# Hybrid decoder trunk on one core: the first chunk of x and the first weight pair loaded in two halves each, on two queues

## The chip, the core and the metric

The kernel runs on one core of one Trainium2 chip. The metric is the device time of one execution in microseconds (us), and a kernel's time is the median of several runs. Its engines are named as in the profile: PE (TensorE; PEld is its weight load), ACT (ScalarE), DVE (VectorE), POOL (GpSimd) and SP (SyncE, which here only issues DMAs). All of them run side by side and are tied together by semaphores alone.

## The reference

Two layers over x of 256 tokens by 2048 (T = 2 token tiles of 128), all in float32. Cut to what matters here:

```
for l in range(DEPTH):                       # DEPTH = 2
    h = rms_norm(x, attn_norm_w[l])
    proj = h @ w_in[l]                       # then attention and Mamba-2 mixer on proj
    ...
    x = x + concat([attn, ssm]) @ w_out[l]
    h = rms_norm(x, ffn_norm_w[l])
    x = x + (silu(h @ w_gate[l]) * (h @ w_up[l])) @ w_down[l]
```

The change touches only the start of the first layer: the load of x, its first norm and the first rows of `w_in[0]`.

## The kernel before

Weights come from HBM in pairs: a pair is two 128-row tiles by 512 columns (512 KB), and there are 368 pairs in a layer. One SP DMA per pair fills one of four slots of `raw` (`RING` = 4). For float32 accuracy at the PE's quick float32r rate, each weight and each activation is split in two: ACT casts `raw` to a high part (`split`, L864, tile `w_hi_s` for the first pairs), DVE subtracts to get the low part (`split_lo`, L1110, `w_lo_s`), and PE adds up three products: high by high, low by high, high by low. SP may load pair n + 4 into a slot once DVE has made the low part of pair n (semaphore `lo_split`).

x is loaded in four chunks of 512 columns (`load_x`, L291, tile `xr`), the first of them as SP's first DMA. PE turns a chunk (`turn_x`, `turned`, L540): eight 128 by 128 transposes into two PSUM banks, four per bank. ACT scales a turned bank by the norm weights into `h_hi` (`x_hi`, L872), DVE forms `h_lo` (`x_lo`, L1119). The norm weights come by a small DMA that ACT issues (L1000), are turned by PE and copied by ACT (L1005, `vecs`).

PE's program at the start is written out in this order: five warm-up products (`WARM`, L719), the turn of the norm weights, the turn of x's first chunk, four bridge products (`BRIDGE`, L726; the trace lists each float32 product as two rows), and the products of pair 0 (`first_products`, L531), in three sweeps of eight: `h_hi` by `w_hi_s`, `h_lo` by `w_hi_s`, `h_hi` by `w_lo_s`. Then come the turn of x's second chunk, the products of pairs 1 and 2 (L695), the turn of the third chunk, pair 3, and so on. Every engine works through its own list in order, so the place of a wait in the list decides what it holds up. The sweep over `h_hi` needs the first bank of the turned chunk and the cast of pair 0.

Of the kernel before, what the change touches and what calls it, by code (L numbers as in the profile page):

```python
# [26 lines left out]
P = 128  # L27
N = 512
# [5 lines left out]
RING = 4  # L34
# [6 lines left out]
def hybrid_decoder(nc, x, attn_norm_w, w_in, q_norm_w, k_norm_w, sinks, conv_w, conv_b, dt_bias, a_log,  # L41
# [36 lines left out]
    PAIRS = P_DOWN + DCH * DOWN  # L78
# [33 lines left out]
    with ctx:  # L112
# [3 lines left out]
        def sem(name):  # L116
            return ctx.enter_context(nc.semaphore(name))
# [7 lines left out]
        raw = sb("raw", [P, RING, 2, N], F32, 512)  # L125
# [7 lines left out]
        w_hi_s = nc.alloc_sbuf_tensor_at("w_hi_s", [P, RING, 2, N], F32R, offset=at_w + 64)  # L133
# [5 lines left out]
        xr = sb("xr", [P, T, D], F32, 128)  # L139
# [59 lines left out]
        sp = nc.alloc_sbuf_tensor_at("sp", [P, 6, T, HS], F32, offset=at_lo + FT * TILE)  # L199
# [32 lines left out]

        raw_landed = [sem(f"raw_landed{i}") for i in range(RING)]
        hi_split = sem("hi_split")
        lo_split = sem("lo_split")
        pair_used = sem("pair_used")
        act_evac = sem("act_evac")
# [2 lines left out]
        x_landed = [sem(f"x_landed{n}") for n in range(4)]  # L240
# [5 lines left out]
        xT_psum, h_hi_ready, h_lo_ready = sem("xT_psum"), sem("h_hi_ready"), sem("h_lo_ready")  # L246
# [40 lines left out]

        def load_x(eng, n):

            cols = slice(n * N, (n + 1) * N)  # L290
            eng.dma_start(xr[:, :, cols], x[0, :, cols].rearrange("(t p) d -> p t d", p=P)).then_inc(x_landed[n], 16)  # L291

        block = ctx.enter_context(nc.Block())


        @block.sync
        def _(sp):
            load_x(sp, 0)

            def load_pair(slot, pair, source):  # L300

                sp.wait_ge(lo_split, pair + 1)
                sp.dma_start(raw[:, slot, :, :], source.rearrange("o (k p) n -> p (o k) n", p=P)) \
                    .then_inc(raw_landed[slot], 16)

            def load_rows(layer):
                one = slice(layer, layer + 1)
                rows = [(V_FFN, ffn_norm_w, KT), (V_SSM, ssm_norm_w, 8), (V_CB, conv_b, 16)]
                if layer:
                    rows.append((V_ATTN, attn_norm_w, KT))  # L310
                for at, src, n in rows:
                    sp.dma_start(vrows[at:at + n, :], src[one, :].rearrange("o (r p) -> (o r) p", p=P)) \
                        .then_inc(rows_landed, 16)
                sp.dma_start(vrows[V_CW:V_CW + CONV_W * 16, :],
                             conv_w[one, :, :].rearrange("o w (r p) -> (o w r) p", p=P)).then_inc(rows_landed, 16)
                for at, src in ((V_Q, q_norm_w), (V_K, k_norm_w)):
                    sp.dma_start(vrows[at:at + 1, :].rearrange("o (w d) -> o w d", w=2),
                                 src[one, :].unsqueeze(1).broadcast_to([1, 2, HEAD])).then_inc(rows_landed, 16)

            def store(n):  # L320
                sp.wait_ge(down_added, (DEPTH - 1) * DCH + n + 1)
                sp.dma_start(out[0, :, n * N:(n + 1) * N].rearrange("(t p) d -> p t d", p=P),
                             xr[:, :, n * N:(n + 1) * N]).then_inc(stored, 16)

            def store_last(t):
                sp.wait_ge(down_added, DEPTH * DCH + t)
                sp.dma_start(out[0, t * P:(t + 1) * P, D - N:D], xr[:, t, D - N:D]).then_inc(stored, 16)

            def source(layer, p):
                one = slice(layer, layer + 1)  # L330
                if p < P_OUT:
                    w, r, col = w_in, 2 * (p % PPG), IN_COLS[p // PPG]
                elif p < P_FF:
                    w, r, col = w_out, OUT_ROWS[p % PPG], (p - P_OUT) // PPG * N
                elif p < P_DOWN:
                    c, q = (p - P_FF) // PER_FF, (p - P_FF) % PER_FF
                    w, r, col = (w_gate, w_up)[q // PPG], 2 * (q % PPG), c * N
                else:
                    n, q = (p - P_DOWN) // DOWN, (p - P_DOWN) % DOWN
                    w, r, col = w_down, 2 * q, n * N  # L340
                return w[one, r * P:(r + 2) * P, col:col + N]

            for layer in range(DEPTH):
                for p in range(PAIRS):
                    load_pair(p % RING, layer * PAIRS + p, source(layer, p))
                    if layer == 0 and p in (1, 3, 4):
                        load_x(sp, (1, 3, 4).index(p) + 1)
                    if layer == 0 and p == 5:
                        load_rows(0)
                    if layer + 1 < DEPTH and p == P_DOWN - PER_FF:  # L350
                        load_rows(layer + 1)
                    if layer == DEPTH - 1 and p >= P_DOWN + DOWN and (p - P_DOWN) % DOWN == 8:
                        store((p - P_DOWN) // DOWN - 1)
            for t in range(T):
                store_last(t)
            sp.wait_ge(stored, (DCH - 1 + T) * 16)
# [142 lines left out]
        def _(pe):  # L499
# [22 lines left out]
            def first_products(bank):  # L522

                for ready, value, h, w in ((h_hi_ready, 1, h_hi, w_hi_s), (h_lo_ready, 1, h_lo, w_hi_s),
                                           (lo_split, 1 + RING, h_hi, w_lo_s)):
                    if ready is h_hi_ready:
                        pe.wait_ge(hi_split, 1)
                    pe.wait_ge(ready, value)
                    for k in range(2):
                        for m in range(CT):  # L530
                            done = nc.tensor.matmul(ps[:, bank + m // 2, m % 2 * TOK:(m % 2 + 1) * TOK],  # L531
                                                    w[:, 0, k, m * P:(m + 1) * P], h[:, k, :],
                                                    start=(k == 0 and ready is h_hi_ready and m % 2 == 0), stop=False,
                                                    skip_group_check=True)
                done.then_inc(pair_used, 1)
# [13 lines left out]
            def turn_x(layer, norm, n):  # L549

                if norm == 1:
                    pe.wait_ge(mixed_added, layer * DCH + (n + 1))
                elif layer == 0:
                    pe.wait_ge(x_landed[n], 16)
                else:
                    pe.wait_ge(down_added, (layer - 1) * DCH + (n + 1))
                if n >= 2:
                    pe.wait_ge(h_lo_ready, layer * 16 + (norm * 8 + 2 * (n - 1)))
                turned(4 + 2 * (n % 2), chunk_tiles(lambda t: xr[:, t, n * N:(n + 1) * N]), xT_psum, 2)
# [160 lines left out]
            for layer in range(DEPTH):  # L720
# [7 lines left out]
                for g in range(G_IN):  # L728
# [8 lines left out]
                    for q in range(PPG):  # L737
                        p = g * PPG + q
# [42 lines left out]
                for n in range(DCH):  # L781
# [4 lines left out]
                    for q, r in enumerate(OUT_ROWS):  # L786
                        p = P_OUT + n * PPG + q
# [66 lines left out]
        def _(act):  # L854
            own = Steps(act, act_step)

            def split(pair):

                slot = pair % RING
                act.wait_ge(raw_landed[slot], 16 * (pair // RING + 1))  # L860
                p = pair % PAIRS
                reaches_next = p < RING - 1 or P_FF <= p < P_FF + RING - 1
                act.wait_ge(pair_used, pair + (2 if reaches_next else 1))
                nc.scalar.copy(split_buffers(p)[0][:, slot, :, :], raw[:, slot, :, :]).then_inc(hi_split, 1)  # L864
# [15 lines left out]
            def squares(layer, out_, src, total, last=False):  # L880
                ins = nc.scalar.activation(out_, src, ACT.Square, accum_out=total)
                if last:
                    ins.then_inc(x_squares, 1)
                else:
                    own.done(ins)

            def x_square(layer, i):

                t, half = i // 2, i % 2
                for n in (2 * half, 2 * half + 1):  # L890
                    act.wait_ge(x_landed[n], 16)
                squares(layer, stage[:, 0].rearrange("p t n -> p (t n)"), xr[:, t, half * 2 * N:(half + 1) * 2 * N],
                        ssx[:, t, half:half + 1], i == 3)

# [99 lines left out]
            def ff_high(layer, c):  # L994
# [4 lines left out]

            act.dma_start(vrows[V_ATTN:V_ATTN + KT, :], attn_norm_w[0:1, :].rearrange("o (r p) -> (o r) p", p=P)) \  # L1000
                .then_inc(first_rows, 16)
            act.wait_ge(ident_ready, 1)
            nc.scalar.activation(dtx[:, 0, :], ident[:, 0:HS], ACT.Silu)
            act.wait_ge(vec_psum, 1)
            nc.scalar.copy(vecs[:, V_ATTN:V_ATTN + KT], ps[:, 6, 0:KT]).then_inc(first_vecs, 1)  # L1005
            act.wait_ge(first_vecs, 1)
            x_hi(0, 0, 0, (0,))
            split(0)
            x_hi(0, 0, 0, (1,))
            split(1)  # L1010
            x_hi(0, 0, 1, (0,))
# [2 lines left out]
            for layer in range(DEPTH):  # L1014
                base = layer * PAIRS
                for p in range(PAIRS):
# [76 lines left out]
                    if layer + 1 < DEPTH and p > P_DOWN + DOWN:  # L1093
                        n, q = (p - P_DOWN) // DOWN - 1, (p - P_DOWN) % DOWN
# [348 lines left out]
```

## Time and profile before

| | |
|---|---|
| time, 3 runs | 2139.39 us median (2137.52 to 2139.66) |
| span of the profiled execution | 2136.7 us |
| PE busy in it | 2127.8 us |
| PE's first product | 2.19 us after the span's start |
| first turn of x | 5.59 us |
| first product of pair 0 | 8.91 us |

The profile is of one more execution, of which the span is the only time listed. The span runs from the first to the last recorded instruction; the median is 2.7 us above it, the quickest run 0.8 us. An engine's busy time against the span says how close the kernel is to being held by that engine alone, and the chain of work that ended last says which instructions set the end.

### The profile page before, as it was taken

The numbers are of one execution on the slowest core, as the hardware profiler recorded it, in microseconds if no ns is written. First come the engines' busy times: TensorE is split into PE (matmuls) and PEld (weight loads), VectorE is DVE, ScalarE is ACT, GpSimd is POOL, SyncE is SP. The second block draws the span as 40 slices with busy tenths as digits, with TensorE's granted clock in tenths as the row PEclk, the third lists the DMA queues.
The fourth block names the chain that finished last, engine by engine and source line by source line (L and its number), as shares of the span: only waits on it lengthen the run. The fifth ranks groups of instructions, "written<-read, shape, count | busy, mean of one in ns | idle before, by whom it ended". The sixth has DMA issues, their size and how long they took to land.

```text
span 2136.7 us, 34343 instructions
## 1 busy us (share of the span) xinstructions
PE 2127.8 (100%) x14793; PEld 1951.6 (91%) x14793; DVE 1235.7 (58%) x1464; ACT 990.8 (46%) x1269; POOL 114.1 (5%) x153
## 2 busy tenths in 40 slices
PE   9999999999999999999999999999999999999999
PEld 9988789999999999888899877899999999998887
DVE  5877865555555555444468778555555555554443
ACT  5545754444444444444445557544444444443332
POOL 2023100000000000000000222000000000000000
PEclk9999999999999999999999999999999999999999
DMA  7654356666666666665656544566666666666664
GB/s 221 179 167 137 127 186 190 192 193 193 197 193 193 197 192 194 190 194 190 191 159 189 160 132 134 190 186 191 194 196 191 196 195 192 196 194 202 205 197 139
DMA packets 203287, 392.76 MB, mean 184 GB/s; under 512 B 12240, under 2 KB 12608, under 8 KB 203136
## 3 DMA queue, kind: packets, MB, share of 16 engines
q1 hardware_dynamic: 202752, 390.24, 60.6%
q8 instruction: 116, 1.90, 0.4%
q0 software_dynamic: 352, 0.33, 0.2%
q14 instruction: 35, 0.29, 0.0%
q10 hardware_dynamic: 32, 0.01, 0.0%
HBM read 388.43 MB, written 2.10 MB: 183 GB/s over the span
## 4 chain that ended last, share of the span: by engine, by line
PE 95%; DVE 2%; ACT 1%; POOL 1%; issue 0%; DMA 0%; DVEq 0%; ACTq 0%
PE ps L695 52%; PE ps L506 39%; PE ps L540 2%; DVE acc L1216 1%; PE ps L675 1%; PE ps L624 0%; PE ps L574 0%; DVE w_lo L1110 0%; POOL acc L438 0%; PE ps L656 0%; PE ps L655 0%; POOL rq L419 0%; DVE w_lo_s L1110 0%; DMA xr<-in_x_dram 0%; DVE sc L1269 0%
## 5 line engine op out<-in xcount | busy, mean ns | idle before, releaser
L695 PE MATMUL ps<-h_hi,w_hi_s 128*128 128x256 f32 x3320 | 920.7, 277 | 0.0
L695 PE MATMUL ps<-h_hi,w_lo_s 128*128 128x256 f32 x3320 | 918.6, 277 | 0.0
L695 PE MATMUL ps<-h_lo,w_hi_s 128*128 128x256 f32 x3320 | 918.6, 277 | 0.0
L1110 DVE TENSOR_TENSOR w_lo_s<-raw,w_hi_s 128x1024 fp32r<-128x1024 f32 x416 | 510.3, 1229 | 474.7 <-ACT w_hi_s L864 474.0
L864 ACT CAST w_hi_s<-raw 128x1024 fp32r<-128x1024 f32 x416 | 436.3, 1050 | 589.1 <-PE ps L695 564.2
L695 PEld LDWEIGHTS ps<-h_hi,w_hi_s 128*128 128x128 f32 x3320 | 624.7, 188 | 0.3 <-issue 0.2
L695 PEld LDWEIGHTS ps<-h_lo,w_hi_s 128*128 128x128 f32 x3320 | 623.5, 188 | 0.1
L695 PEld LDWEIGHTS ps<-h_hi,w_lo_s 128*128 128x128 f32 x3320 | 623.4, 188 | 0.0
L1110 DVE TENSOR_TENSOR w_lo<-raw,w_hi 128x1024 fp32r<-128x1024 f32 x320 | 397.1, 1245 | 315.6 <-ACT w_hi L864 315.3
L864 ACT CAST w_hi<-raw 128x1024 fp32r<-128x1024 f32 x320 | 335.6, 1049 | 359.9 <-PE ps L506 340.0
L506 PE MATMUL ps<-w_hi,f_hi 128*128 128x512 f32 x956 | 296.2, 391 | 0.0
L506 PE MATMUL ps<-w_hi,f_lo 128*128 128x512 f32 x956 | 294.7, 389 | 0.0
L506 PE MATMUL ps<-w_lo,f_hi 128*128 128x512 f32 x956 | 294.3, 389 | 0.0
L506 PEld LDWEIGHTS ps<-w_hi,f_lo 128*128 128x128 f32 x956 | 179.4, 188 | 37.6
L506 PEld LDWEIGHTS ps<-w_lo,f_hi 128*128 128x128 f32 x956 | 179.4, 188 | 37.5
L506 PEld LDWEIGHTS ps<-w_hi,f_hi 128*128 128x128 f32 x956 | 177.8, 188 | 35.9 <-issue 0.3
L506 PE MATMUL ps<-w_hi,h_hi 128*128 128x512 f32 x320 | 106.1, 412 | 0.0
L506 PE MATMUL ps<-w_hi,h_lo 128*128 128x512 f32 x320 | 99.5, 392 | 0.0
L506 PE MATMUL ps<-w_lo,h_hi 128*128 128x512 f32 x320 | 98.9, 390 | 0.0
L506 PEld LDWEIGHTS ps<-w_hi,h_lo 128*128 128x128 f32 x320 | 60.1, 188 | 13.5
L506 PEld LDWEIGHTS ps<-w_lo,h_hi 128*128 128x128 f32 x320 | 60.1, 188 | 13.5
L506 PEld LDWEIGHTS ps<-w_hi,h_hi 128*128 128x128 f32 x320 | 56.4, 189 | 13.9 <-issue 4.6
(203 smaller groups left out, 988.9 us busy)
## 6 DMA issues: line engine op xcount, KB each, us to landing
raw<-in_w_gate_dram SPq DMA_DIRECT2D x176, 512.0 KB, 3.7
raw<-in_w_up_dram SPq DMA_DIRECT2D x176, 512.0 KB, 3.7
raw<-in_w_down_dram SPq DMA_DIRECT2D x176, 512.0 KB, 4.6
raw<-in_w_in_dram SPq DMA_DIRECT2D x144, 512.0 KB, 3.6
raw<-in_w_out_dram SPq DMA_DIRECT2D x64, 512.0 KB, 4.5
xr<-in_x_dram SPq DMA_DIRECT2D x4, 512.0 KB, 8.5
out_dram<-xr SPq DMA_DIRECT2D x3, 512.0 KB, 6.7
out_dram<-xr SPq DMA_DIRECT2D x2, 256.0 KB, 2.4
```

Source lines behind the costliest of these rows:

```text
L506: done = nc.tensor.matmul(ps[:, bank + t, :], lhs[:, rows + k, t * P:(t + 1) * P], w[:, slot, k, :], start=(first and k == 0 and w is w_hi ...
L540: done = nc.tensor.transpose(ps[0:src.shape[1], bank + at // N, at % N:at % N + src.shape[0]], src, ident[0:src.shape[0], 0:src.shape[0]])
L675: last = nc.tensor.matmul(ps[half * HEAD:(half + 1) * HEAD, 4, keys * P:TOK], vtok[:, keys, j, :], pT[:, half, keys * TOK:TOK + keys * P], ...
L695: done = nc.tensor.matmul(ps[:, bank + m // 2, m % 2 * TOK:(m % 2 + 1) * TOK], w[:, slot, k, m * P:(m + 1) * P], h[:, rows + k, :], start= ...
L864: nc.scalar.copy(split_buffers(p)[0][:, slot, :, :], raw[:, slot, :, :]).then_inc(hi_split, 1)
L1110: v_.tensor_tensor(lo[:, slot, :, :], raw[:, slot, :, :], hi[:, slot, :, :].bitcast(F32), ALU.subtract).then_inc(lo_split, 1)
L1216: ins = v_.scalar_tensor_tensor(acc[:, m, s:TOK], u[:, 0:TOK - s], tap(CONV_W - 1 - s), acc[:, m, s:TOK], ALU.mult, ALU.add)
```

## The change

`load_x` now loads chunk 0 as two DMAs of 256 columns each (256 KB), with the semaphores `x_first` and `x_landed[0]`, and ACT issues them, behind its norm-weight DMA; they were one DMA at the head of SP's list. Pair 0 is loaded by SP as two DMAs of one 128-row tile each (256 KB), with `raw_first` and `raw_landed[0]`. PE turns the first four tiles of chunk 0 behind `x_first`, and the other four behind `x_landed[0]`. ACT casts pair 0 in two instructions of 512 columns, and the first sweep of PE's products waits for the first of them before its first four products and for the second before the other four. ACT's sum of squares waits for both halves of x.

```diff
         def load_x(eng, n):
 
-            cols = slice(n * N, (n + 1) * N)
-            eng.dma_start(xr[:, :, cols], x[0, :, cols].rearrange("(t p) d -> p t d", p=P)).then_inc(x_landed[n], 16)
+            parts = 2 if n == 0 else 1
+            for i in range(parts):
+                cols = slice(n * N + i * N // parts, n * N + (i + 1) * N // parts)
+                eng.dma_start(xr[:, :, cols], x[0, :, cols].rearrange("(t p) d -> p t d", p=P)) \
+                    .then_inc(x_landed[n] if i == parts - 1 else x_first, 16)
...
         def _(sp):
-            load_x(sp, 0)
...
-                    load_pair(p % RING, layer * PAIRS + p, source(layer, p))
+                    if layer * PAIRS + p == 0:
+                        for k in range(2):
+                            sp.dma_start(raw[:, 0, k, :], source(0, 0)[0, k * P:(k + 1) * P, :]) \
+                                .then_inc((raw_first, raw_landed[0])[k], 16)
+                    else:
+                        load_pair(p % RING, layer * PAIRS + p, source(layer, p))
...
-                    if ready is h_hi_ready:
-                        pe.wait_ge(hi_split, 1)
                     pe.wait_ge(ready, value)
                     for k in range(2):
+                        if ready is h_hi_ready:
+                            pe.wait_ge((first_half, hi_split)[k], 1)
                         for m in range(CT):
...
+                elif layer == 0 and n == 0:
+                    halves = chunk_tiles(lambda t: xr[:, t, 0:N])
+                    for i in range(2):
+                        pe.wait_ge((x_first, x_landed[0])[i], 16)
+                        turned(4 + i, [(at - i * N, src) for at, src in halves[4 * i:4 * i + 4]], xT_psum)
+                    return
                 elif layer == 0:
                     pe.wait_ge(x_landed[n], 16)
...
             act.dma_start(vrows[V_ATTN:V_ATTN + KT, :], attn_norm_w[0:1, :].rearrange("o (r p) -> (o r) p", p=P)) \
                 .then_inc(first_rows, 16)
+            load_x(act, 0)
...
             x_hi(0, 0, 0, (0,))
-            split(0)
+            for k in range(2):
+                act.wait_ge((raw_first, raw_landed[0])[k], 16)
+                nc.scalar.copy(w_hi_s[:, 0, k, :], raw[:, 0, k, :]).then_inc((first_half, hi_split)[k], 1)
             x_hi(0, 0, 0, (1,))
```

SP's list at the very start of the program, before the change (`xr` is x in its chunks, `raw` the ring of weight pairs):

```order
L291 DMA xr<-in_x_dram 128x2x512
L303 DMA raw<-in_w_in_dram 128x2x512 [waits lo_split] x2
L291 DMA xr<-in_x_dram 128x2x512
L303 DMA raw<-in_w_in_dram 128x2x512 [waits lo_split] x2
L291 DMA xr<-in_x_dram 128x2x512
```

and with the change:

```order
L351 DMA raw<-in_w_in_dram 128x512 x2
L307 DMA raw<-in_w_in_dram 128x2x512 [waits lo_split]
L295 DMA xr<-in_x_dram 128x2x512
L307 DMA raw<-in_w_in_dram 128x2x512 [waits lo_split] x2
L295 DMA xr<-in_x_dram 128x2x512
```

Chunk 0 of x has left SP's list, and pair 0 stands at its head as two DMAs. ACT's list at the start, before:

```order
L1000 DMA vrows<-in_attn_norm_w_dram 16x128
L1003 ACT_TABLE_LOAD
L1003 ACTIVATE dtx<-ident 128x16 [waits ident_ready]
L1005 COPY vecs<-ps 128x16 [waits vec_psum]
L872 ACTIVATE h_hi<-ps,vecs 128x256 [waits xT_psum,first_vecs]
L872 ACTIVATE h_hi<-ps,vecs 128x256
L864 CAST w_hi_s<-raw 128x1024 [waits pair_used,raw_landed0]
L872 ACTIVATE h_hi<-ps,vecs 128x256 [waits xT_psum]
```

and with the change (`dtx` is only a target for the first activation):

```order
L1017 DMA vrows<-in_attn_norm_w_dram 16x128
L295 DMA xr<-in_x_dram 128x2x256 x2
L1021 ACT_TABLE_LOAD
L1021 ACTIVATE dtx<-ident 128x16 [waits ident_ready]
L1023 COPY vecs<-ps 128x16 [waits vec_psum]
L887 ACTIVATE h_hi<-ps,vecs 128x256 [waits xT_psum,first_vecs]
L887 ACTIVATE h_hi<-ps,vecs 128x256
L1028 CAST w_hi_s<-raw 128x512 [waits raw_first]
L1028 CAST w_hi_s<-raw 128x512 [waits raw_landed0]
L887 ACTIVATE h_hi<-ps,vecs 128x256 [waits xT_psum]
```

Two DMA issues now stand ahead of ACT's table load, and one cast has become two. PE's list at the turn of chunk 0, before (`ident` by `xr` is the turn, `ident` alone the bridge):

```order
L540 MATMUL ps<-ident,vrows 128x16 [waits first_rows]
L540 MATMUL ps<-ident,xr 128x128 [waits x_landed0]
L540 MATMUL ps<-ident,xr 128x128 x7
L726 MATMUL ps<-ident 128x128 x4
L531 MATMUL ps<-h_hi,w_hi_s 128x256 [waits h_hi_ready,hi_split]
L531 MATMUL ps<-h_hi,w_hi_s 128x256 x7
```

and with the change:

```order
L549 MATMUL ps<-ident,vrows 128x16 [waits first_rows]
L549 MATMUL ps<-ident,xr 128x128 [waits x_first]
L549 MATMUL ps<-ident,xr 128x128 x3
L549 MATMUL ps<-ident,xr 128x128 [waits x_landed0]
L549 MATMUL ps<-ident,xr 128x128 x3
L741 MATMUL ps<-ident 128x128 x4
L540 MATMUL ps<-h_hi,w_hi_s 128x256 [waits first_half,h_hi_ready]
L540 MATMUL ps<-h_hi,w_hi_s 128x256 x3
L540 MATMUL ps<-h_hi,w_hi_s 128x256 [waits hi_split]
L540 MATMUL ps<-h_hi,w_hi_s 128x256 x3
```

The same instructions stand in the same order; the turn and the first sweep each have a wait in their middle, and the bridge still comes behind the whole turn.

## Rows read from the trace of the kernel before

**Rows 1.** The page's parts on busy time and on the chain that ended last.
```profile
PE 2127.8 (100%) x14793; PEld 1951.6 (91%) x14793; DVE 1235.7 (58%) x1464; ACT 990.8 (46%) x1269; POOL 114.1 (5%) x153
PE 95%; DVE 2%; ACT 1%; POOL 1%; issue 0%; DMA 0%; DVEq 0%; ACTq 0%
```

**Rows 2.** PE's waits in the whole span: us in total, times, longest us.
```profile
PE ps L719 <- POOL numbers L375: 2.2, 1, 2.2
PE ps L540 <- ACT acc L931: 1.3, 2, 0.7
PE ps L540 <- DMA xr<-in_x_dram: 0.7, 1, 0.7
PE ps L540 <- POOL acc L438: 0.7, 2, 0.3
```

**Rows 3.** The chain that ended last, first 30 us: start us, us, what.
```profile
0.81 4.74 DMA xr<-in_x_dram
...
5.59 1.97 PE ps L540 x8
7.56 1.71 PE ps L726 x8
9.26 3.60 PE ps L531 x24
12.87 0.87 PE ps L540 x8
...
20.38 5.66 PE ps L695 x48
```

**Rows 4.** Timeline, first 21 us: start us, us, engine, line, operation, [idle before <- releaser].
```profile
0.80 0.46 ACTq L1000 DMA_DIRECT2D vrows<-in_attn_norm_w_dram  x1
0.81 0.44 SPq L291 DMA_DIRECT2D xr<-in_x_dram  x1
1.29 1.28 ACT L1003 ACT_TABLE_LOAD   x1 [1.29 <-PEq L1432]
...
4.62 0.28 PE L540 MATMUL ps<-ident,vrows 16*128 16x16 f32 x1
4.94 0.17 ACT L1005 COPY vecs<-ps 128x16 f32<-128x16 f32 x1 [2.15 <-PE ps L540]
...
6.80 0.84 ACT L872 ACTIVATE h_hi<-ps,vecs 128x256 fp32r<-128x256 f32 x2 [1.69 <-PE ps L540]
...
7.53 1.04 ACT L864 CAST w_hi_s<-raw 128x1024 fp32r<-128x1024 f32 x1
...
8.91 2.05 PE L531 MATMUL ps<-h_hi,w_hi_s 128*128 128x256 f32 x8
...
10.77 1.19 PE L531 MATMUL ps<-h_lo,w_hi_s 128*128 128x256 f32 x8
...
11.79 1.08 PE L531 MATMUL ps<-h_hi,w_lo_s 128*128 128x256 f32 x8
...
19.11 1.23 DVE L1110 TENSOR_TENSOR w_lo_s<-raw,w_hi_s 128x1024 fp32r<-128x1024 f32 x1 [0.81 <-ACT w_hi_s L864]
```

**Rows 5.** DMA, first 20 us: GB/s in 40 slices of half a us.
```profile
GB/s 0 0 0 33 121 283 164 277 311 320 373 393 418 414 406 397 393 393 389 385 406 389 418 401 136 68 117 244 330 381 416 402 365 254 193 274 382 388 347 366
```

**Rows 6.** DMA issues of 1 to 2 us: count, KB each, us to landing.
```profile
xr<-in_x_dram SPq DMA_DIRECT2D x1, 512.0 KB, 4.7
vrows<-in_attn_norm_w_dram ACTq DMA_DIRECT2D x1, 8.0 KB, 3.6
```

**Rows 7.** DMA queues, 2 to 3 us: packets, MB, share of 16 engines.
```profile
q1 hardware_dynamic: 95, 0.19, 83.6%
q10 hardware_dynamic: 26, 0.01, 3.0%
```

**Rows 8.** The page's DMA totals of the whole span.
```profile
DMA packets 203287, 392.76 MB, mean 184 GB/s; under 512 B 12240, under 2 KB 12608, under 8 KB 203136
```

**Rows 9.** Windows: us, each engine's busy (x count), PEclk, DMA share, GB/s.
```profile
8.00:10.00 2.00, 2.00 (x11) 2.00 (x11) 1.94 (x4) 2.00 (x4) 2.00 (x5) 1.00 1.04 390
```

More of the change, by code:

```diff
@@ L234, in hybrid_decoder @@
         hi_split = sem("hi_split")
+        first_half = sem("first_half")
+        x_first, raw_first = sem("x_first"), sem("raw_first")
         lo_split = sem("lo_split")
@@ L891, in x_square @@
                     act.wait_ge(x_landed[n], 16)
+                    if n == 0:
+                        act.wait_ge(x_first, 16)
                 squares(layer, stage[:, 0].rearrange("p t n -> p (t n)"), xr[:, t, half * 2 * N:(half + 1) * 2 * N],
```

## The prediction

> **What bounds the kernel now.** I read the page first: PE is busy for 2127.8 of 2136.7 us, and the chain that ended last is 95% PE [rows 1]. PE's waits come next, and they are few: 2.2 us before its first product, 0.7 us for x's first chunk, and 2.0 us in four waits of both layers for ACT and POOL [rows 2]. So nothing done to another engine counts unless it moves PE's start or opens a hole in PE's list. The third view, the chain over the first 30 us, shows where PE's list really starts: x's first DMA from 0.81 to 5.54 us, then eight turn rows (1.97), eight bridge rows (1.71), 24 products of pair 0 (3.60), the next turn (0.87), pair 1, all without a gap [rows 3]. The reader is to see two things. PE is fed by x, not by the weights: the cast of pair 0 ends at 7.53 + 1.04 = 8.57 us, before the bridge is through at 9.26. And everything behind 5.59 us is PE work in a row, so the end moves by what the end of the turn of chunk 0 moves.
>
> Two later places could swallow or add to such a shift. Pair 4's low part, the first that waits for a late DMA, is ready at 19.11 + 1.23 = 20.34 us [rows 4]; 48 product rows (pairs 3 and 4) begin at 20.38 [rows 3], so pair 4's half of them begins 2.83 us later, at 23.2, and has 2.9 us of slack. Between 42 and 60 us and around 140 us the chain goes through ACT, DVE and POOL, but that work hangs on PE's own results, so it moves along.
>
> **The time to beat.** PE's list allows x to come earlier only a little: the turn of the norm weights ends at 4.62 + 0.28 = 4.90, the turn of x starts at 5.59 [rows 4]. The gain is at most 0.69 us, whatever the halves do, because the first pair's products stand behind the bridge and the whole turn.
>
> **x's two halves.** Before, x is the first thing that the DMA engines carry. Adding up the slices (GB/s times 0.5 us): 0.22 MB by 3.0 us, 0.44 by 4.0, 0.75 by 5.0, 0.94 by 5.5, 1.14 by 6.0, 1.55 by 7.0, 1.76 by 7.5 [rows 5]. x's 0.524 MB are thus through at about 4.27 us, and PE sees them at 5.54, 1.27 later. Now x is issued by ACT behind the norm weights, at about 0.80 + 0.46 = 1.26 and, an issue later, 1.72 us [rows 4], not at 0.81, and SP's queue holds pair 0, pair 1 and chunk 1 in its place from 0.81 on. How is a second queue served beside a full first one? The trace has one case: the norm weights, 8 KB on ACT's queue, took 3.6 us to land against 4.7 for the 512 KB beside them [rows 6], and between 2 and 3 us, 26 of ACT's packets went between 95 of SP's [rows 7]. The engines alternate, and a small transfer gains little by being small.
>
> So I take x's packets as starting at about 2.7 us (the norm weights' issue leads their packets of the 2 to 3 us window by 1.2 us or more, and x is issued 0.46 later), with 0.13 MB already moved for SP. From there the share decides. It has two bounds:
> - equal bytes: half 1 is through when 0.13 + 0.52 = 0.66 MB have moved, at 4.7 us, half 2 at 0.13 + 1.05 = 1.18 MB, 6.1 us. With the 1.27 us: landed at 6.0 and 7.4.
> - equal packets: the page's 392.76 MB in 203287 packets are 1.93 KB each [rows 8], one row of a 512-column tile; a row of half a chunk is 1 KB. x then gets one byte in three: half 1 at 0.92 MB, 5.45 us, half 2 at 1.70 MB, 7.4 us. Landed at 6.7 and 8.65.
>
> The turn of the second half ends PE's turn, half of 1.97 us later: 8.4 us by equal bytes, 9.6 by equal packets, against 7.56 before. That is +0.8 to +2.1 us. I take the middle, **+1.5 us**: packets are what the queues' row counts, which speaks for the upper bound, but the slow slices from 2 to 4 us (121 to 283 GB/s against about 400 later) leave room for a second queue to be carried beside the first, which speaks for the lower.
>
> The Trainium skill (DMA: Bandwidth & Descriptors, Rules for kernel authors) speaks against this part: spreading transfers over SP and ACT does not help bandwidth, because all queues run on the same 16 engines and interleave. The same page (Queues, rings and completion order) has each engine go round the queues packet by packet. The trace agrees in that 26 and 95 packets are mixed [rows 7]. By the page, taken as one packet each in turn, the sum would be the upper bound.
>
> **Pair 0 in halves.** Its casts: a 128x16 copy takes 0.17 us and the 128x1024 cast 1.04 [rows 4], so a half takes about 0.17 + 0.87/2 = 0.61, two 1.21: 0.17 us more on ACT. ACT forms the first `h_hi` some 1.21 us behind the turn's start as before (5.59 to 6.80), now at 7.2 to 7.9, ends it 0.84 later, and has the casts done by 9.3 to 10.0. The products start behind the bridge, at 7.4 + 0.98 + 1.71 = 10.1 or 8.65 + 2.69 = 11.3. So neither half of the cast holds PE, nothing is gained by having the first half earlier, and the 0.17 us is hidden by the bridge with over 0.8 us to spare. Without that cover it would cost up to 0.17. Queued behind the casts are the second `h_hi` bank and pair 1's cast; pair 1's products begin 4.48 us behind the start of pair 0's (3.60 + 0.87), which covers both. DVE's low part of pair 0 (1.23 us) then ends at 10.5 to 11.2 and is needed only by the third sweep, over 3 us later. It also frees the slot for pair 4, whose load is issued 0.7 to 1.3 us later than at present; that comes out of the 2.9 us of slack above.
>
> **The two issues on ACT.** They take 2 x 0.46 us and push the table load from 1.29 to about 2.2; it ends at 3.5, and the small activation behind it before 4.0. ACT next needs to act at 4.94 [rows 4]: no cost. SP loses one issue of 0.44 us and gains one. Later DMAs see the same bytes ahead of them.
>
> **PE's clock.** PE's products run at two rates, a factor of two apart like the clock's two levels: the first sweep starts at 8.91 and the second at 10.77, 0.23 us a product (1.2 GHz); the third starts at 11.79 and ends at 12.87 with the chain's 24 products, some 0.12 us each (2.4 GHz) [rows 3, 4]. The profile's granted clock reads 1.00 in this stretch all the same [rows 9], so I go by the products. The rate rose at about 10.7 us, some 3 us behind the start of the bridge. In my sum the rise moves with the bridge, at no cost. That it comes later is a rival.
>
> Sum: turn of chunk 0 +1.5, casts 0, issues 0, clock 0: +1.5 us. Against the profiled span: 2136.7 + 1.5 = 2138.2; the runs' median stands 2.7 above that span, so 2139.39 + 1.5 = **2140.9 us**.
>
> **Rivals.**
> 1. The halves do what their form suggests. ACT's queue is carried quickly, half 1 is there by 4.9 us and half 2 before the first half is turned. PE's turn starts up to 0.69 us earlier: 2138.7 to 2139.4. For it: the norm weights landed at 0.80 + 3.6 = 4.4, so ACT's queue is not starved. Against it: those were 8 KB, and half 1 alone is 32 times as much. It decides from the point where half 2 lands before 6.57 (7.56 less the 0.98 of its turn). Chance 0.25.
> 2. The clock rises late. Now PE idles from 4.9 to 6.0 or later and again between the halves, and the rise of before came behind unbroken work. If it comes only after pair 0 and the second turn, 16 products cost 0.115 us more each and the 8 turn rows (1.97 - 0.87): 1.8 + 1.1 = 2.9 us. With 1.5 that is +4.4, 2143.8 us, slower by 0.2%. A rise one or two sweeps late gives 2141.8 to 2142.8 and belongs with the forecast's range. Chance of the full price 0.08.
> 3. The shift is hidden: half 2 lands within a few tenths of 6.57, or a later wait swallows it. 2139.4. Against it: the chain is PE without a gap. Chance 0.05.
>
> The forecast, late by 0.8 to 2.1 us with the clock's rise moved along or a little more, has 0.62.
>
> **Range.** 0.2% is 4.3 us, about what a measurement of this kernel can tell from no change; the three runs alone spread over 2.1 us. Rival 1's best, 2138.7, and the clock at its worst, 2143.8, are the outer cases; with a us for the run's own spread below, and the last part of rival 2 left out, 2137.8 to 2143.2. The forecast's own is 2140.2 to 2142.8. Almost every case lies within 0.2%: faster 0.02 (no mechanism, chance alone), slower 0.08 (rival 2), same 0.90.
>
> **What would show it.** The first row of PE's turn of chunk 0 starts at 6.0 to 6.7 us; there is a second wait of PE for x's DMA, of some 0.4 to 1 us, between the two groups of four; x's halves take 4.7 us or more from issue to landing; the first product of pair 0 starts at 9.7 to 11.0 instead of 8.91, straight behind the bridge, with no wait for the casts; pair 4 still arrives in time. The prediction is wrong if the turn starts at or before 5.6 us, if PE waits for the casts, or if the clock's rise moves by much more than the bridge.

## The result and the profile after

The changed kernel took 2142.11 us (median of 21 runs, 2141.07 to 2142.68), the kernel before beside it 2138.84 (2137.49 to 2139.80): a ratio of 1.0014, 95% interval 1.0008 to 1.0019. It is slower by 3.3 us, clear of its own noise and below 0.2% (4.3 us). The forecast's sign and range held; the size, +1.5 us, was a little under half of what came.

The page of the changed kernel, part on busy time:

```profile
PE 2129.1 (99%) x14793; PEld 1952.5 (91%) x14793; DVE 1235.6 (58%) x1464; ACT 990.8 (46%) x1270; POOL 114.2 (5%) x153
```

The span is 2140.1 us against 2136.7, and PE is busy for only 1.3 us more [rows 1]: most of the difference is waiting. The chain that ended last, at its start (start us, us, what), answers to [rows 3]:

```profile
0.80 0.42 ACTq L1017
...
1.25 0.44 ACTq L295
...
1.72 6.89 DMA xr<-in_x_dram
...
8.66 1.12 PE ps L549 x4
9.78 1.71 PE ps L741 x8
11.48 3.72 PE ps L540 x24
15.20 0.87 PE ps L549 x8
16.07 2.73 PE ps L710 x24
```

The chain still starts with x, but with its second half: issued at 1.72, landed at 8.61 us. PE's turn ends at 9.78 instead of 7.56, 2.22 us later, and everything behind it is the same chain moved along. The timeline of the same stretch, against [rows 4]:

```profile
5.77 1.11 PE L549 MATMUL ps<-ident,xr 128*128 128x128 f32 x4 [0.86 <-DMA xr<-in_x_dram]
6.99 0.84 ACT L887 ACTIVATE h_hi<-ps,vecs 128x256 fp32r<-128x256 f32 x2 [1.86 <-PE ps L549]
7.72 1.14 ACT L1028 CAST w_hi_s<-raw 128x512 fp32r<-128x512 f32 x2
...
8.66 1.12 PE L549 MATMUL ps<-ident,xr 128*128 128x128 f32 x4 [1.78 <-DMA xr<-in_x_dram]
...
11.14 2.06 PE L540 MATMUL ps<-h_hi,w_hi_s 128*128 128x256 f32 x8
12.99 1.30 PE L540 MATMUL ps<-h_lo,w_hi_s 128*128 128x256 f32 x8
14.13 1.07 PE L540 MATMUL ps<-h_hi,w_lo_s 128*128 128x256 f32 x8
```

The first half is there at 5.73, no earlier than the whole chunk before (5.55). PE turns four tiles, then waits 1.78 us for the other half. The two half casts are done at 8.86, 2.3 us before the first product could use them. PE's waits for x have grown from 0.7 us [rows 2] to 2.6:

```profile
PE ps L549 <- DMA xr<-in_x_dram: 2.6, 2, 1.8
```

The DMA queues say whose turn it was. Packets, MB and share of the engines, from 4 to 5 us and then from 5 to 6 us (q10 is ACT's queue, q1 SP's):

```profile
q10 hardware_dynamic: 224, 0.22, 66.6%
q1 hardware_dynamic: 72, 0.12, 34.9%
```
```profile
q1 hardware_dynamic: 151, 0.31, 81.0%
q10 hardware_dynamic: 77, 0.07, 21.4%
```

From 4 to 5 us ACT's queue carries the first half of x at nearly twice SP's bytes. From 5 to 6 it has the second half, beside pair 1, and gets a fifth of their time. A steady share by packets or by bytes, on which the forecast was built, gives no such turn from one us to the next.

### The profile page after: what moved, and what is told of

Its sections match the earlier page's. It is cut to its first block, busy times and chain, and to the rows that moved or that the text cites. A ratio compares the mean times of both kernels' runs of the same rounds, so it can differ in the third digit from the quotient of the medians.

```text
span 2140.1 us, 34345 instructions
## 1 busy us (share of the span) xinstructions
PE 2129.1 (99%) x14793; PEld 1952.5 (91%) x14793; DVE 1235.6 (58%) x1464; ACT 990.8 (46%) x1270; POOL 114.2 (5%) x153
## 4 chain that ended last, share of the span: by engine, by line
PE 95%; DVE 2%; ACT 1%; POOL 1%; issue 0%; DMA 0%; ACTq 0%; DVEq 0%
PE ps L710 52%; PE ps L515 39%; PE ps L549 2%; DVE acc L1236 1%; PE ps L690 1%; PE ps L639 0%; PE ps L589 0%; DMA xr<-in_x_dram 0%; DVE w_lo L1130 0%; POOL acc L447 0%; PE ps L671 0%; PE ps L670 0%; POOL rq L428 0%; DVE w_lo_s L1130 0%; DVE sc L1289 0%
## 5 line engine op out<-in xcount | busy, mean ns | idle before, releaser
L515 PEld LDWEIGHTS ps<-w_hi,h_lo 128*128 128x128 f32 x320 | 60.0, 188 | 13.4
L515 PEld LDWEIGHTS ps<-w_lo,h_hi 128*128 128x128 f32 x320 | 60.1, 188 | 13.4
```

Of the source, the lines that this page charges most:

```text
L515: done = nc.tensor.matmul(ps[:, bank + t, :], lhs[:, rows + k, t * P:(t + 1) * P], w[:, slot, k, :], start=(first and k == 0 and w is w_hi ...
```

## The experiments

Every one is a whole kernel. The times are medians of 11 runs, each beside 15 or 33 runs of the kernel before on the same chip. Their intervals are about 0.0009 on either side, 1.9 us, so single times are read with care and the start is read from each profile. The ratio and its interval weigh all runs and can differ a little from the ratio of the two medians. The before of the first four experiments, of the next four and of the last come from three chips (2139.06, 2138.32, 2137.80), so a kernel is compared with the before in its own row and not with the times of other rows:

| kernel | x's last part lands | first product of pair 0 | first of pair 1 | time | before | ratio |
|---|---|---|---|---|---|---|
| before (profiles 1, 2) | 5.55, 5.68 | 8.91, 9.04 | 13.50, 13.35 | | | |
| changed (profiles 1, 2) | 8.61, 8.90 | 11.14, 11.42 | 15.83, 16.72 | | | |
| x's halves first on SP | about 5.0 | 8.17 | 11.79 | 2137.62 | 2139.06 | 0.9994 (0.9985 to 1.0002) |
| x whole on ACT | 6.31 | 9.69 | 13.68 | 2139.68 | 2139.06 | 1.0004 (0.9995 to 1.0013) |
| pair 0's halves only | 5.73 | 9.10 | 13.08 | 2139.18 | 2139.06 | 0.9999 (0.9990 to 1.0008) |
| x by token tile on ACT | 8.43 | 11.81 | 15.43 | 2141.45 | 2139.06 | 1.0011 (1.0002 to 1.0020) |
| SP holds pair 1 back | about 5.9 | 8.62 | 13.53 | 2139.19 | 2138.32 | 1.0007 (0.9998 to 1.0015) |
| x's halves on ACT, pair whole | 8.74 | 11.25 | 16.22 | 2141.10 | 2138.32 | 1.0012 (1.0003 to 1.0021) |
| x's halves on SP, pair whole | about 5.0 | 9.13 | 12.82 | 2137.53 | 2138.32 | 0.9996 (0.9987 to 1.0005) |
| short bridge | about 5.0 | 7.54 | 11.24 | 2137.02 | 2138.32 | 0.9995 (0.9986 to 1.0004) |
| x's halves first on ACT | 5.97 | 7.40 | 11.10 | 2136.97 | 2137.80 | 0.9999 (0.9990 to 1.0008) |

**x's halves first on SP.** The same halves, on one queue, ahead of the weights.

```diff
         def _(sp):
+            load_x(sp, 0)
...
                 .then_inc(first_rows, 16)
-            load_x(act, 0)
```

> The changed kernel, but x's two halves are issued by SP at the head of its list, ahead of pair 0's two halves; ACT issues only the norm weights. Theory S (the second half is late because ACT's queue shares the DMA engines with SP's full queue): with nothing ahead of it x lands as before or earlier, half 1 at 4.6 to 5.2 us, half 2 by 5.8, so pair 0's products start at 8.3 to 8.9 us after the span's start and the time is 2138.2 to 2138.8, about 0 to 0.7 us below the kernel before. Theory P (rows of 1 KB instead of 2 KB are what makes x slow, in any queue): half 2 lands at 7 us or later, products start at 9.7 or later, 2140 to 2141. Theory C (the casts and waits by halves hold PE): products start late although both halves are there, 2140 or more.

Timeline of this kernel:

```profile
4.84 1.97 PE L550 MATMUL ps<-ident,xr 128*128 128x128 f32 x8
...
8.17 1.18 PE L541 MATMUL ps<-h_hi,w_hi_s 128*128 128x256 f32 x8
```

PE starts its turn at 4.84, straight behind the turn of the norm weights, and has no hole in it. This is the 0.7 us that the change was at most worth, and splitting x is what gives it. Theories P and C fell: rows of 1 KB are not slow here, and the casts hold nothing. The time is 1.4 us below before, with an interval that just includes no change.

**x whole on ACT.** The kernel before with x's first chunk moved to ACT's list.

```diff
         def _(sp):
-            load_x(sp, 0)
...
                 .then_inc(first_rows, 16)
+            load_x(act, 0)
```

> The kernel before with one edit: x's first chunk, whole, is issued by ACT behind the norm weights instead of by SP at its head. No halves anywhere. Theory S: its 2 KB rows alternate with SP's 2 KB rows, so x lands at about 7.2 to 7.8 us instead of 5.5 and all eight turns come behind that; products start 1.7 to 2.2 us later than before, 2140.6 to 2141.2. Theory P: only the later issue counts (0.45 us), x lands at about 6.0, products start at 9.4, 2139.3.

It landed at 6.31 us, between the two theories. The chain, and the queues from 4 to 5 us:

```profile
1.22 5.09 DMA xr<-in_x_dram
...
6.36 1.97 PE ps L539 x8
```
```profile
q10 hardware_dynamic: 150, 0.31, 93.0%
q1 hardware_dynamic: 26, 0.02, 7.2%
```

For a whole us ACT's queue had the engines almost to itself, though SP had pair 1 and chunk 1 issued. x whole, on the same queue, was 2.3 us sooner than x's second half in the changed kernel. Moving x to ACT's queue costs under 0.8 us at the start; the loss needs the split as well.

**Pair 0's halves only.** x whole and first on SP, pair 0 in two DMAs, two casts, two waits (the `load_x` and `turn_x` edits undone, and x's load back on SP).

```diff
-            parts = 2 if n == 0 else 1
+            parts = 1
...
-                        pe.wait_ge((x_first, x_landed[0])[i], 16)
+                        pe.wait_ge(x_landed[0], 16)
```

> The kernel before with pair 0 alone in halves: two DMAs of 256 KB, two casts, two waits in the first sweep; x whole and first on SP. Theories S and P: nothing changes, products start at 8.9 us, the time is that of before within 0.3 us. Theory C: products start later than 8.9, the time is higher by 0.5 us or more.

No effect: products at 9.10 us straight behind the bridge, 2139.18 against 2139.06. Theory C is out.

**x by token tile on ACT.** Rows of 2 KB instead of 1 KB, in two DMAs as before; PE waits for both of them before its first turn.

```diff
+                for t in range(T):
+                    eng.dma_start(xr[:, t, cols], x[0, t * P:(t + 1) * P, cols]) \
+                        .then_inc((x_first, x_landed[0])[t], 16)
```

> The changed kernel, but chunk 0's two DMAs on ACT's queue are its two token tiles (rows of 2 KB as before) instead of its two column halves (rows of 1 KB). The turn of either bank needs both, so PE waits for both first. If the queues take turns packet by packet whatever a packet holds, x's second DMA lands clearly earlier than the 8.6 us of the changed kernel, at 7.2 to 7.6 us; products then start at 7.4 + 1.97 + 1.71, about 11.1, and the time is within 0.3 us of the changed kernel. If the queues share by bytes, it still lands at about 8.6, products start at 12.3 and the time is 1 us above the changed kernel.

The second DMA landed at 8.43 us:

```profile
1.72 6.71 DMA xr<-in_x_dram
...
8.56 1.94 PE ps L552 x8
```

So the packet-by-packet share, the forecast's upper bound, had the right landing (8.65) for a wrong reason: with packets twice as large it should have been 1 us sooner. The Trainium skill (DMA: Bandwidth & Descriptors, Queues, rings and completion order) has each engine go round the queues packet by packet. The changed kernel's packets of 5 to 6 us are mixed, but 77 to 151 and not one for one, and the 150 to 26 packets with x whole on ACT fit it less. The time did not come out 1 us above the changed kernel, though PE's turn ended 0.7 us later. In the profiled execution the products ran at the full rate almost from their first one, 2.74 us for 24 instead of 3.72.

**SP holds pair 1 back.** The changed kernel; SP waits for x before pair 1.

```diff
                                 .then_inc((raw_first, raw_landed[0])[k], 16)
+                        sp.wait_ge(x_landed[0], 16)
```

> The changed kernel, but SP waits for x's second half to land before it issues pair 1 and everything behind it; only pair 0 (512 KB) stands beside x. Theory S (the second half is late because SP's later loads, above all pair 1, are served beside it): half 2 lands at 6.0 to 6.8 us instead of 8.6, the turn ends at 7.6 or before, pair 0's products start at 9.0 to 9.5. What pairs 1 to 4 and chunk 1 then lose may come back as waits of PE: the time is 2139 to 2141. Rival L (the late issue and a second completion of its own on ACT's queue cost the time, whatever SP does): half 2 still lands at 8 or later, time at 2142 or above.

The chain of this kernel:

```profile
1.25 3.99 DMA xr<-in_x_dram
...
5.29 1.97 PE ps L550 x8
7.26 1.71 PE ps L742 x8
8.96 3.93 PE ps L541 x24
```

With SP silent, both halves came in time for one unbroken turn, 0.3 us sooner than before the change. Rival L fell: ACT's queue is not slow in itself, pair 1 and chunk 1 beside the second half are what delays it. ACT's cast of pair 4 then began at 19.56 us instead of 18.03, the third chunk's `h_hi` and `h_lo` came behind it, PE waited 0.3 us for that `h_lo`, and the time is 0.9 us above before, not clear of noise.

**x's halves on ACT, pair 0 whole.** The pair's part of the change undone.

```diff
-            for k in range(2):
-                act.wait_ge((raw_first, raw_landed[0])[k], 16)
-                nc.scalar.copy(w_hi_s[:, 0, k, :], raw[:, 0, k, :]).then_inc((first_half, hi_split)[k], 1)
+            split(0)
```

> The changed kernel with pair 0 whole again (one DMA, one cast, one wait); x's halves stay on ACT's queue. Theory S: half 2 is as late as in the changed kernel, 8 to 8.7 us, and the time within 0.5 us of it, 2141.6 to 2142.6. Rival C (the pair's halves are part of the loss, by two issues of SP ahead of pair 1 or by the casts): half 2 lands by 7.5 and the time falls by 1 us or more.

Half 2 at 8.74 us, 2141.10 against 2138.32, +2.8 us: the late landing is there without the pair's halves, and so is the loss, as far as these intervals tell (the changed kernel lost 3.3).

**x's halves on SP, pair 0 whole.** The same edit on the first experiment, with the load made whole too.

```diff
-                    if layer * PAIRS + p == 0:
-                        for k in range(2):
-                            sp.dma_start(raw[:, 0, k, :], source(0, 0)[0, k * P:(k + 1) * P, :]) \
-                                .then_inc((raw_first, raw_landed[0])[k], 16)
-                    else:
-                        load_pair(p % RING, layer * PAIRS + p, source(layer, p))
+                    load_pair(p % RING, layer * PAIRS + p, source(layer, p))
```

> x's halves at the head of SP's list, as in the run that put them there, but pair 0 whole. If the pair's halves give nothing, PE's turn starts at 4.9 us as there, products at 8.2 to 8.4, behind the bridge or at most 0.3 us behind it for the whole cast (6.9 + 1.04 = 7.9), and the time is within 0.4 us of that run: 2137.3 to 2138.0. If the pair's halves gave the gain: 2138.5 or more.

```profile
1.81 6.11 DMA raw<-in_w_in_dram
...
7.94 1.05 ACT w_hi_s L875
...
9.13 3.06 PE ps L536 x24
```

I had misjudged this one: I took pair 0 to be there when x is. With x early, it is the pair that is late. It lands at 7.92, and PE waits 1.0 us for its cast. So the pair's halves are worth 1.0 us at the first product once x no longer holds it, and nothing as long as it does. The time is 0.8 us below its before, which these runs do not tell from the first experiment's 1.4, in spite of it.

**Short bridge.** The first experiment with half the bridge.

```diff
-BRIDGE = 4
+BRIDGE = 2
```

> x's halves at the head of SP's list, pair 0 in halves, and two bridge products instead of four. The turn ends at 6.8 us, two bridge products at 7.67; the first half of the cast is ready at about 7.45 and the second at 7.95. If PE's own list holds the start, products begin at 7.5 and the time falls by up to 0.8 us more, to 2136.8. If the supply of pair 4 (loaded only when pair 0's low part is done, 9.2 us, and landed at 17.5 in that run) holds what comes next, or the clock rises later for want of the bridge, the head start is given back by 25 us and the time stays at 2137.6 or above.

2137.02 against 2138.32, 1.3 us below before; the kernel with the long bridge was 1.4 below. The head start was given back. The chain of this kernel, from the load of pair 4 on:

```profile
9.20 7.89 DMA raw<-in_w_in_dram
...
19.45 6.58 DMA raw<-in_w_in_dram
...
33.64 0.34 DVE wdt_s L1154
...
34.12 3.92 PE ps L590 x32
```

The `dt` products start at 34.12 us here and at 34.11 with the long bridge (35.51 before the change). Both wait for a chain of loads whose first link is issued when pair 0's low part is done, 9.2 us in both. So PE's earlier start is lost to that chain in these two executions, and the start at 34.1 is 1.4 us below before's. It is no fixed floor: in the profile of the next experiment, where the load is issued at 9.06 us, the `dt` products start at 33.12.

**x's halves first on ACT.** The first DMAs of the two lists exchanged.

```diff
         def _(sp):
+            sp.dma_start(vrows[V_ATTN:V_ATTN + KT, :], ...).then_inc(first_rows, 16)
...
-            act.dma_start(vrows[V_ATTN:V_ATTN + KT, :], ...).then_inc(first_rows, 16)
             load_x(act, 0)
```

> The changed kernel with the first DMAs of the two lists exchanged: ACT issues x's two halves first (at about 0.80 and 1.25 us), SP issues the norm weights ahead of pair 0's halves and pair 1 (the last at about 2.1 us). Both queues are as full as in the changed kernel. Theory O (a DMA is served by when it was issued, whichever queue it is in; half 2 was late because it was issued at the same moment as pair 1): half 2, now issued 0.9 us ahead of pair 1, lands by 6.3 us, PE turns without a hole, products of pair 0 start at 8.2 to 9.2, time 2137 to 2138.5. Theory S2 (the two queues share alike from the moment both have work): half 2 lands at 6.8 to 7.6, the turn has a hole of 0.5 us or more, time 2139 to 2140.

```profile
1.28 4.69 DMA xr<-in_x_dram
...
6.02 0.66 PE ps L551 x4
6.68 0.89 PE ps L743 x8
7.57 2.89 PE ps L542 x24
```

Both queues are as full as in the changed kernel, and the second half still landed at 5.97 us, 2.6 us sooner, for being issued 0.44 us sooner and pair 1 0.48 us later (2.19 us). That is theory O's landing, and below theory S2's. Of the time the profiled execution says little: PE was at the full rate from the second half's turn on, 0.89 us for eight bridge rows against 1.71, and its span, 2134.4 us, is the shortest of all, while the median, 2136.97, is 0.8 us below before and not clear of it.

**Both kernels once more.** One profiled execution each, no edit.

> The kernel before, unchanged, for a second profile. In its first profile PE's products of the second layer between 1147 and 1169 us came 0.1134 us apart, in all five profiles of other kernels 0.1178, which makes 0.84 us; and PE's rate rose within the second sweep of pair 0, in four other profiles within the first or the bridge. If both vary by themselves from one execution to the next, this profile differs from the first in one or both (slow stretch in the second layer, span up by 0.8 us; rise earlier by a sweep, span down by 0.4 to 1 us). If the stretch is a matter of the kernel, it is fast here again.

> The changed kernel, unchanged, for a second profile. x's second half lands at 8.4 to 8.8 us again if the lateness is of the kernel, and PE's turn has the same hole. The rate's rise may lie a sweep earlier or later and move the span by up to 1 us with it.

The chain of the changed kernel's second profile, and under it a line of the same view from the second layer:

```profile
1.73 7.17 DMA xr<-in_x_dram
...
8.94 1.12 PE ps L549 x4
10.06 1.71 PE ps L741 x8
11.76 4.33 PE ps L540 x24
```
```profile
1150.46 21.78 PE ps L710 x192
```

and that line in its first profile:

```profile
1149.83 22.62 PE ps L710 x192
```

Both kernels' spans differ by 3.4 us in either pair of profiles (2140.1 and 2136.7, 2139.9 and 2136.5), but not in the same places. In the first pair the end of the turn makes 2.2 us, pair 0's products 0.1, and the stretch of 192 products in the second layer 0.84. In the second the end of the turn makes 2.4 (10.06 against 7.68), pair 0's products 1.0 (4.33 against 3.33), and the stretch nothing: it took 21.78 us in both. The stretch varies by itself, in either layer, and the change did not make it.

## Why the prediction came out as it did

- **What bounds the kernel: right.** The end moved with the end of the turn of chunk 0. No later place swallowed the shift; pair 4's slack was not used up.
- **The two issues on ACT and the casts at no cost: right.** The table load went to 2.25 us and was hidden, the casts took 1.14 us together (forecast 1.21), and undoing the pair's halves left +2.8 us in place.
- **The step that was mis-sized: the landing of x's second half.** The forecast put it between 7.4 and 8.65 us and took the middle. It came at 8.61 and 8.90; the turn's end moved by 2.2 and 2.4 us, not 1.5. The first half came at 5.73, ahead of its own range of 6.0 to 6.7. Three of the signs that I had named thus failed: PE's turn began at 5.77 and 5.69 us and not from 6.0 on, its second wait for x was 1.78 and 2.13 us and not 0.4 to 1, and the first product stood at 11.14 and 11.42 and not by 11.0.
- **Two errors in that landing went opposite ways.** I had 1.27 us from the last byte of x to its landing, taking it that the DMA engines carried x alone at first. Where x has ACT's queue to itself the trace shows that step. The changed kernel's last packets of that queue, from 8.2 to 8.3 us:

```profile
q10 hardware_dynamic: 2, 0.00, 1.1%
```

  None follow before the landing at 8.61, so the step is 0.3 to 0.4 us. It is the same with x whole on ACT (last packets before 6.0, landed 6.31) and with the halves first on ACT (5.7, 5.97). Both bounds therefore had a landing step 0.9 us too long, and a transfer that ended too early: 6.1 and 7.4 us against 8.2 to 8.3, when SP's queue had moved 1.5 MB and ACT's 0.53. That the upper bound, 8.65, meets the measured 8.61 is luck.
- **The time, 2140.9, stands closer to 2142.11 than the step to the step.** It was added to a median of three runs, 2139.39; that of the 21 runs beside the changed kernel was 2138.84. These 0.55 us are luck too.
- **The mechanism under that size was wrong.** I had two constant shares, by bytes or by packets. The runs showed that a transfer's place depends much on when it is issued, across both queues: x whole, issued before pair 1, had the engines nearly for itself from 4 to 5 us (6.31); the second half, issued at the same moment as pair 1 (1.72 and 1.71), was mixed with it and with chunk 1 (8.61); with SP held back, or with the halves issued before pair 1, it landed by 6.0. Larger packets changed little (8.43). It is no strict order of issue: SP's queue had moved 1.14 MB by 7.0 us, more than pairs 0 and 1, so a part of chunk 1, issued 0.47 us behind the second half, was carried ahead of that half's last packets; and with pair 0 whole, pair 1 went out some 0.3 us earlier than the second half and that half landed no later than in the changed kernel's own two profiles (8.74). How the engines order work of two queues inside was only inferred from these landings and counts.
- **The clock: priced at nothing, and it cost something in these profiles.** The two profile pairs put 0.1 and 1.0 us on pair 0's products. That is rival 2 in part, a rise a few products or a sweep late: in the second pair it moved by 4.5 us (10.5 to 15.0), the bridge by 2.4, which was a sign of being wrong. That the change makes it later on average is not shown: pair 0's 24 products took 3.60 and 3.33 us in the two profiles of before, and 3.72, 4.33, 3.99 and 2.74 in the four with a late x. The step of one product was also read too large: starts are 0.21 and not 0.23 us apart at the slow rate, so 16 products would cost 1.6 us more and not 1.8. Of the 3.3 us, about 2.3 are thus the turn's end; the remaining 1.0 is the clock in one pair of profiles, the stretch of 192 products in the other. How it divides over 21 runs stays open, since the runs that are only timed show neither.
- **Rival 1, the faster start, was real but elsewhere.** Its ceiling of 0.69 us at the turn was reached (4.84 against 5.59 us with the halves first on SP, 0.75). It needed x's halves issued ahead of the weights. At the first product it was 0.74 us, and the clock's early rise in that profile brought pair 1's first product forward by 1.0 us more (11.79 against 13.50).

A version that beats the changed kernel: with x's halves first on SP and pair 0 in halves the ratio to before is 0.9994 (up to 1.0002) against the changed kernel's 1.0014 (from 1.0008), 0.2% or 4.3 us, which is clear. That it also beats the kernel before, by 1.4 us, is not shown, since its interval includes no change. All four kernels that issue x's halves first lie 0.8 to 1.4 us below their before, none of them clear by itself.

## What to carry to other kernels

When a first transfer is what the critical engine waits for, keep it ahead of the large loads in the order of issue: split it if the consumer can start on a part, and issue both parts first, on whichever queue. A second queue gave no second set of engines here (66.6% and 34.9% of the same 16 engines from 4 to 5 us), and a half that was issued 0.47 us after its fellow landed 2.9 us after it. Holding the other loads back until x was there also brought x early, but made a later load late and won nothing. A part that is off the path (pair 0 here) should be tried again in halves once the part ahead of it has moved.

## What the runs showed that I had not expected

- The order of service between two queues changes from one us to the next: 150 packets of ACT's against 26 of SP's between 4 and 5 us with x whole on ACT, 77 against 151 between 5 and 6 us in the changed kernel.
- PE's rate rose at very different moments. Taken from where the starts of PE's rows go from 0.21 to about 0.115 us apart (1.2 to 2.4 GHz), the rise came at 11.0 and 10.5 us in the two profiles of the kernel before, at 13.4 and 15.0 in those of the changed one, at about 8.2 with x's halves first on SP, and with them first on ACT at about 5.6, within the turn of the first half. The Trainium skill (TensorE: Matmul & The Clock Gate, Part 1) says that the point of the rise depends on the execution; these profiles agree, and the granted clock of the views reads 1.00 through all of it. A kernel's first 15 us can differ by over 1 us between executions for this alone.
- A stretch of 192 products in each layer takes either 21.78 or 22.62 us, 0.1134 or 0.1178 us a product, by the execution and not by the kernel: in the second layer 21.78 in both profiles of before and in the second of the changed kernel, 22.62 in its first; in the first layer 22.62 in all four of these and 21.78 with x's halves first on ACT. The cause stays open.
